# A decoder layer on eight cores: the last query block's products of a differential tile's first step are issued one iteration later

## The edit

`pe_values_diff` leaves out block j = 3 in the first step of every tile. The two products of that block are issued in the next iteration of `pe_mixer`, after that iteration's scores and ahead of its projection item, its turn and its products. `pe_av` of a first step is signalled by them. Nothing else moves, and the amount of work is the same.

```diff
     def pe_values_diff(e, s, i):
         st = STEPS[i]
...
         if st.masked:
             e.wait_ge(dve_m, s * MASKS[NS] + MASKS[i + 1])
-        for j in range(st.jj, 4):
+        pe_diff_blocks(e, s, i, range(st.jj, 4 if st.m > 0 else 3))
+
+    def pe_diff_blocks(e, s, i, js):
+        st = STEPS[i]
+        par, slot = st.u % 2, (s * NS + i) % 4
+        t = 4 * st.u + st.qt
+        for j in js:
             for c in range(2):
                 n = 2 * j + c
                 if st.m == 0 and n % 3 == 0:
...
-        ins.then_inc(pe_av, 1)
+        if js[-1] == 3:
+            ins.then_inc(pe_av, 1)
...
         for i in range(NS + LAG):
             if i < NS:
                 pe_scores(e, s, i)
+                if i > LAG and STEPS[i - LAG - 1].kind == "A" and STEPS[i - LAG - 1].m == 0:
+                    pe_diff_blocks(e, s, i - LAG - 1, (3,))
                 if FILL[i] is not None:
                     pe_item(e, s, FILL[i])
```

More of the change, by code:

```diff
@@ L672, in pe_values_diff @@
         st = STEPS[i]
-        par, slot = st.u % 2, (s * NS + i) % 4
-        t = 4 * st.u + st.qt
+        par = st.u % 2
         e.wait_ge(act_e, s * NS + i + 1)
```

## The computation

```python
def one_block(args):
    qblk, bi = args
    s = jnp.einsum('bqhcd,bkhcd->bhcqk', qblk, k).astype(jnp.float32) * scale
    qpos = bi * BLOCK + jnp.arange(BLOCK)
    mask = kpos[None, :] <= qpos[:, None]
    p = jax.nn.softmax(jnp.where(mask, s, -jnp.inf), axis=-1)
    attn = p[:, :, 0] - lam * p[:, :, 1]
    return jnp.einsum('bhqk,bkhe->bqhe', attn.astype(v.dtype), v)
```

## The kernel as it stood

| | before |
|---|---|
| median time, us | 3018.84 |
| profiled execution's own time, us | 3014.04 |
| span of its slowest core, us | 3012.3 |
| TensorE busy | 2843.2 us, 94% |
| VectorE busy | 1284.9 us, 43% |
| ScalarE busy | 1093.1 us, 36% |
| share of TensorE in the chain that ended last | 83% |
| products of the differential heads (line 688), TensorE | 183.6 us in 2176 matmuls |
| scores of the differential heads (line 660), TensorE | 114.5 us in 640 matmuls |

### One profiled run, no edit

One profiled execution on the slowest core, in us unless ns is written; L12 is line 12 of the kernel. 1 busy time (PEld: TensorE's weight loads), 2 busy tenths in 40 slices (PEclk: granted clock), 3 DMA queues, 4 the chain that ended last, 5 costly groups with the idle time before them and its releaser, 6 DMA issues.

```text
span 3012.3 us, 54471 instructions; the slowest of 8 cores (2997.5 to 3012.3 us)
## 1 busy us (share of the span) xinstructions
PE 2843.2 (94%) x19216; PEld 1428.3 (47%) x19216; DVE 1284.9 (43%) x2331; ACT 1093.1 (36%) x1726; POOL 209.0 (7%) x364
## 2 busy tenths in 40 slices
PE   5999999888999999999998999999889989999999
PEld 2444444555555444444443444445555554444444
DVE  3443335345343523444354543253544345433335
ACT  3111115577655521111370111166666565111114
POOL 0000010001000000000000000100100010000000
PEclk8899999999999999999999999999999999999999
DMA  7222230211224322222356222301112241122222
GB/s 171 36 43 43 43 57 11 49 24 22 57 59 103 57 56 43 43 36 39 74 174 175 37 30 41 57 29 33 29 30 60 58 111 32 29 42 43 43 36 112
DMA packets 96067, 170.48 MB, mean 57 GB/s; under 512 B 28864, under 2 KB 33088, under 8 KB 95808
## 3 DMA queue, kind: packets, MB, share of 16 engines
q0 software_dynamic: 47232, 86.00, 18.2%
q1 hardware_dynamic: 48576, 81.00, 8.5%
HBM read 215.19 MB, written 25.17 MB: 80 GB/s over the span
## 4 chain that ended last, share of the span: by engine, by line
PE 83%; DVE 5%; issue 4%; ACT 4%; DMA 3%; DVEq 0%; SPq 0%; ACTq 0%
PE pall L558 20%; PE pall L564 19%; PE pall L579 19%; PE pall L629 7%; PE pall L767 4%; PE pall L688 4%; PE pall L634 3%; PE pall L660 2%; PE pall L666 2%; DMA y<-U 2%; PE pall L716 1%; PE pall L540 1%; ACT U L910 1%; DVE junk L1176 1%; DVE U L1181 1%
## 5 line engine op out<-in xcount | busy, mean ns | idle before, releaser
L878 ACT ACTIVATE U<-pall 128x512 f32<-128x512 f32 x352 | 210.1, 598 | 1426.0 <-PE pall L558 1414.4
L558 PE MATMUL pall<-hT,U 128*128 128x512 bf16 x2816 | 676.7, 384 | 9.1 <-ACT hT L838 4.6
L564 PE MATMUL pall<-hT,U 128*128 128x512 bf16 x2816 | 672.6, 382 | 7.4 <-DVE U L1032 7.4
L1032 DVE TENSOR_TENSOR U<-U,pall 128x512 bf16<-128x512 f32 x352 | 241.4, 687 | 962.4 <-PE pall L564 933.5
L579 PE MATMUL pall<-U 128*128 128x512 bf16 x2816 | 619.7, 380 | 5.8 <-DVE x_sb L1023 5.8
L1023 DVE SCALAR_TENSOR_TENSOR x_sb<-pall,x_sb 128x512 f32<-128x512 f32 x640 | 439.4, 690 | 118.4 <-DVE x_sb L1023 62.4
L910 ACT ACTIVATE U<-pall 128x1024 bf16<-128x1024 f32 (+1 forms) x472 | 422.7, 933 | 146.9 <-PE pall L666 78.1
L564 PEld LDWEIGHTS pall<-hT,U 128*128 128x128 bf16 x2816 | 277.6, 99 | 347.5 <-issue 21.3
L558 PEld LDWEIGHTS pall<-hT,U 128*128 128x128 bf16 x2816 | 277.3, 99 | 347.8 <-issue 22.1
L579 PEld LDWEIGHTS pall<-U 128*128 128x128 bf16 x2816 | 274.3, 98 | 330.6 <-issue 9.7
L1147 DVE TENSOR_TENSOR U<-U,maskb 128x1024 bf16<-128x1024 bf16 (+1 forms) x280 | 143.1, 515 | 279.8 <-ACT U L910 279.6
(11 more groups left out here) (82 smaller groups left out, 1606.4 us busy)
## 6 DMA issues: line engine op xcount, KB each, us to landing
U<-ffn_gate POOLq DMA_DIRECT2D x88, 256.0 KB, 4.5
U<-ffn_up POOLq DMA_DIRECT2D x88, 256.0 KB, 5.7
U<-ffn_down POOLq DMA_DIRECT2D x88, 256.0 KB, 6.3
x_sb<-x SPq DMA_DIRECT2D x32, 512.0 KB, 12.2
y<-U SPq DMA_DIRECT2D x32, 512.0 KB, 3.7
U<-w_in POOLq DMA_DIRECT2D x48, 256.0 KB, 5.8
U<-U SPq DMA_DIRECT2D x128, 64.0 KB, 2.0
x_sb<-v_turn SPq DMA_DIRECT2D x16, 512.0 KB, 4.6
```

The source lines that it names most:

```text
L558: ins = e.matmul(pb[k], lhsT=wg_r[c % 4][:, dc * 128:(dc + 1) * 128], rhs=hT[:, dc, ts], start=dc == 0, stop=dc == 7)
L564: ins = e.matmul(pb[2 + k], lhsT=wu_r[c % 4][:, dc * 128:(dc + 1) * 128], rhs=hT[:, dc, ts], start=dc == 0, stop=dc == 7)
L878: e.activation(out=sg[:, k, :], in_=pb[k], func=AF.Silu).then_inc(act_silu, 1)
L1032: e.tensor_tensor(out=aT[:, c % 8, tq * 512:(tq + 1) * 512], in0=sg[:, k, :], in1=pb[2 + k], op=ALU.mult).then_inc(dve_aT, 1)
```

## Timing with the edit

Change in run time: -0.36%.

The changed kernel takes 3009.48 us (median of 9 runs; 3020.48 us for the kernel before in the same 9 rounds). The ratio is 0.9964, 95% interval 0.9952 to 0.9977: 10.9 us less, between 7 and 14.5. Runs in which one die had a lower granted clock (up to 3431 us) are left out of this ratio and of every later one.

What follows compares the result with a forecast made beforehand. TensorE was taken to set the pace where the change acts. 30 stops x 0.33 us of scores gave 9.9 us, of which about 9.5 stay: 3018.8 minus 9.5 gives 3009.3 us, range 3003 to 3016 us.

Steps and rivals of the forecast that it cites:

- The stop shrinks but stays: First step of a tile: TensorE's stop ahead of block 3's products falls from 0.93 to about 0.60 us, not to nothing.
- The term of 30 x 0.33 us = 9.9 us: At 30 stops of TensorE, one pair of scores, 0.33 us, now runs inside each stop: 9.9 us.
- 9.5 us in all: Whole kernel: nearly all of the 9.9 us, about 9.5 us, stays as gain at the end.
- TensorE sets the pace: Where the change acts, TensorE is the limit; its 30 stops for VectorE's third link add up to 27.8 us.
- The waits for ScalarE neither shrink nor grow: TensorE's waits for ScalarE, 13.7 us in 35 times, stay as they were.
- Both engines shift by one and the same amount, and nearly all of it stays: After the moved pair, TensorE and ScalarE both gain about 0.3 us a stop; about 9.5 us reaches the end.
- The other side, 3025 us: If VectorE's result came no later than the pair, 32 held-back exponentials lose 0.20 us each, 6.4 us: 3025 us.

Runs made afterwards that it cites:

- The first attempt: Kernel before, with VectorE's scaling, subtraction and square of blocks 1 and 2 narrowed from 128 columns to one; 3003.21 us, ratio 0.9947.

## Looking back

### Why the prediction was right, and where its sizes were off

**The main cause.** In the first step of each differential tile TensorE stopped until VectorE had subtracted the last block of the tile before, and behind that stop stood scores which needed nothing of it. Issued ahead of it, they run while TensorE would have stood idle. The stops fell from 27.8 to 18.7 us, the two differential stages became 11.2 us shorter, and the kernel 10.9 us (ratio 0.9964, 0.9952 to 0.9977). That the stop is the cause is shown by taking it away: with VectorE's link cut so short that TensorE never waited for it (most of three blocks' output is left out), the old order took 2986.76 us and the new one 2987.68 us, so the same move gained nothing.

**The stop shrinks but stays.** The prediction had it fall from 0.93 to 0.60 us, since one pair of scores is shorter than the wait. It fell to 0.62 us on average, 30 times. Right.

**The term of 30 x 0.33 us = 9.9 us, and 9.5 us in all.** The 0.33 us is the time from one pair of scores to the products behind it. It measured 0.37 us a stop, 11.2 us. The sum left out what else changes behind the stop. Before, the late pair was followed by scores after 0.20 us and by the next products after 0.53 us. Now the next products follow the pair itself. In tiles of eight, twelve and sixteen steps (24 of the 30 stops) they do so after 0.14 to 0.17 us, so TensorE saves 0.36 to 0.39 us; in tiles of eight steps the pair also comes 0.05 us later than before, which leaves 0.33. That is what these tiles gained: 0.33, 0.37 and 0.41 us.

**"TensorE sets the pace."** In the six tiles of four steps it did not. There TensorE comes to the next products only 0.29 us sooner, yet the tile gains 0.38. The exponential stood 0.75 us behind the pair and now stands 0.37 us behind it, 0.38 us less. The last two scores ahead of the next projection item waited 0.22 and 0.30 us for ScalarE, and now wait 0.15 and 0.30, so ScalarE's path sets the pace and its 0.38 counts. That the sum came so near with TensorE's 0.33 alone is in part luck.

**"The waits for ScalarE neither shrink nor grow."** Nearly right: the idle time ahead of the scores went from 14.1 to 13.7 us. The listed waits fell by more, 13.7 us in 35 to 12.4 us in 29, because some shrank below the 0.15 us from which they are listed.

**"Both engines shift by one and the same amount, and nearly all of it stays."** This was argued, and it was the step that mattered. The amounts are near each other: the exponential starts 0.34 to 0.38 us sooner, TensorE's next products 0.29 to 0.39 us. The runs show from both sides that this is needed. Letting TensorE alone run further ahead (the pair behind the next step's products as well) took another 15.7 us off the listed stops, gave 8.7 us of them back as waits for ScalarE, and left the kernel at ratio 0.9965; the stages kept 4.1 us, gained in the tiles of eight steps. Letting ScalarE alone start earlier (eight slots instead of four) left the kernel at 0.9961 and the stages 0.8 us shorter. Outside the tiles of eight steps both paths behind VectorE's subtraction are about equally long, and the change shortened both at once.

**The other side, 3025 us.** It supposed that VectorE's result came no later than the pair would, and a price of 0.20 us for each held-back exponential. The result did come later, 30 times. With the wait really gone (the cut link) the stages put the price at 0.9 us in all and not 6.4. In one tile ScalarE then sat idle 0.30 us ahead of the exponential, against 0.26 in the old order, and the tile took 3.55 us against 3.51.

**What a stop is worth.** The prediction took the worth of a stop to be its recorded idle time, which is enough for a stop that only shrinks. Narrowing VectorE's work so that all 30 stops stayed took 16.0 us off them and 16.0 us off the kernel (ratio 0.9947). Taking all 30 away took 27.8 us of idle time off and 33.2 us off the stages (ratio 0.9886, 34.4 us). In one tile a stop of 0.70 us was worth 4.37 - 3.51 = 0.86 us. Over all 30, in the mean of 8 cores, the late pair starts 32.7 us sooner after its tile's first product, 4.9 us more than the idle time, 0.16 us each. That fits the tail of the matmul ahead of the stop: a run of eight products shows 0.62 us and one of six 0.50, so products start 0.06 us apart, yet each is recorded with 0.22 us; a stop begins in the record only when that tail has ended. 0.22 less 0.06 is 0.16. The Trainium skill says the same of the tail ("TensorE: Matmul & The Clock Gate", "Step-by-step: what each phase is for" and "Single matmul latency"): the drain of one matmul overlaps the filling of the next, while one that stands alone can't hide it, and a warm matmul of N columns has a latency of (398 + N)/2.4 ns. By that rule, 129 columns give 220 ns, an estimate from the page; the rows here have a median of 221 ns. The profile's matmul ends are modelled, so these 221 ns are no independent proof of the rule. The recorded idle time rests on such ends; the starts, which show the 32.7 us, do not.

### What to carry to other kernels

- When an engine that works in program order stops for another's result, look at what stands behind it: work that doesn't need the result goes ahead of the stop, and gains the shorter of its own time and the stop.
- Then ask which engines resume from that result. If two do, along paths of about equal length, a move that frees only one of them is mostly handed back at their next meeting; moves that shorten both are kept.
- Before an experiment is to show "nothing is left to hide", read in its trace that the wait is really gone. The first attempt here left 11.8 of 27.8 us, and looked like a refutation.

### What the hardware showed that was not expected

- A shrunk stop gave back its idle time (16.0 us for 16.0 us), a removed one about 0.16 us more, as much as the recorded tail of the matmul ahead of it.
- Narrowing VectorE's instructions from 128 columns to one saved little: scaling 0.41 to 0.28 us, subtraction 0.35 to 0.22 us. With blocks 1 and 2 narrowed the stops fell by 0.53 us each; they vanished only when whole instructions were dropped or put behind the one that TensorE waited for, and block 3's were narrowed too.
